# Stick-breaking attention: keep written over the scores in PSUM, behind beta, with three buffers for beta and A

**Trace summary.** One profiled execution on the slowest core, in us unless ns is written; L12 is line 12 of the kernel. 1 busy time (PEld: TensorE's weight loads), 2 busy tenths in 40 slices (PEclk: granted clock), 3 DMA queues, 4 the chain that ended last, 5 costly groups with the idle time before them and its releaser, 6 DMA issues. The chain is left out here.

```text
span 3910.6 us, 59293 instructions
## 1 busy us (share of the span) xinstructions
PE 3280.9 (84%) x21743; PEld 2108.3 (54%) x21744; DVE 1427.0 (36%) x2566; ACT 903.4 (23%) x1979; POOL 961.2 (25%) x828
## 2 busy tenths in 40 slices
PE   5699999999788888877877787996399999899960
PEld 1245454577478777754544443554266666566640
DVE  0130303131256565557878774234111111011126
ACT  0111111111111111136666663322011111111111
POOL 0000000000133333347778773000300000000014
PEclk7799999999789999979889998998699999999985
DMA  7411010101122322210000021334368667946348
GB/s 285 168 41 68 38 64 38 49 33 52 39 72 74 100 92 83 97 54 23 14 12 12 9 89 46 113 117 152 125 251 300 250 227 271 397 163 238 110 159 300
DMA packets 226922, 471.57 MB, mean 121 GB/s; under 512 B 20940, under 2 KB 63588, under 8 KB 225780
## 3 DMA queue, kind: packets, MB, share of 16 engines
q1 hardware_dynamic: 169720, 331.01, 24.0%
q10 hardware_dynamic: 44704, 100.48, 7.1%
q0 software_dynamic: 12384, 38.59, 3.0%
HBM read 354.81 MB, written 115.21 MB: 120 GB/s over the span
## 5 line engine op out<-in xcount | busy, mean ns | idle before, releaser
L593 PE MATMUL p_pm<-hT,w_in 128*128 128x512 f32 (+1 forms) x1600 | 563.5, 515 | 9.7 <-issue 8.1
L1713 POOL TENSOR_TENSOR a_A<-a_prod,a_A 128x512 f32<-128x512 f32 (+4 forms) x328 | 457.3, 1414 | 146.8 <-DVE a_prod L1656 125.5
L593 PEld LDWEIGHTS p_pm<-hT,w_in 128*128 128x128 f32 x1600 | 305.1, 191 | 268.2 <-issue 241.2
L2368 DVE TENSOR_TENSOR e_h_<-e_sg,e_pu 128x128 f32<-128x128 f32 x162 | 46.6, 288 | 830.2 <-PE e_pu L2258 830.2
L2258 PE MATMUL e_pg<-e_wg,e_xT 128*64 128x256 f32 x2592 | 301.8, 386 | 17.2 <-DMA e_wu<-in_w_up 14.8
L2270 PE MATMUL e_py<-e_wd,e_hT 128*64 128x512 f32 x1296 | 313.8, 603 | 0.0
L1534 PE MATMUL a_tr<-ident,a_A 128*128 128x128 f32 (+1 forms) x1104 | 196.3, 306 | 130.8 <-POOL a_A L1713 129.7
L2258 PE MATMUL e_pu<-e_wu,e_xT 128*64 128x128 f32 x5184 | 296.8, 273 | 0.0
L2243 POOL DMA_INDIRECT e_x_<-h_d,e_idx_ x82 | 77.6, 947 | 891.4 <-DVE e_idx_ L2359 891.4
L2258 PEld LDWEIGHTS e_pu<-e_wu,e_xT 128*64 128x64 f32 x5184 | 288.7, 137 | 11.5
L1656 DVE TENSOR_TENSOR_SCAN a_prod<-a_keep,a_prod,a_fresh 128x512 f32<-128x512 f32 (+3 forms) x192 | 255.7, 1351 | 64.0 <-ACT a_keep L1584 63.1
(11 more groups left out here) (317 smaller groups left out, 4158.6 us busy)
## 6 DMA issues: line engine op xcount, KB each, us to landing
e_wg<-in_w_gate SPq DMA_DIRECT2D x32, 2048.0 KB, 9.9
e_wu<-in_w_up SPq DMA_DIRECT2D x32, 2048.0 KB, 15.4
e_wd<-in_w_down SPq DMA_DIRECT2D x32, 2048.0 KB, 17.4
w_ada<-in_w_ada SPq DMA_DIRECT2D x12, 2048.0 KB, 15.5
y_d<-d_zero SPq DMA_DIRECT2D x16, 1536.0 KB
y_d<-e_y_ ACTq DMA_DIRECT2D x162, 128.0 KB, 4.4
w_in<-in_w_in ACTq DMA_DIRECT2D x8, 1796.0 KB, 9.1
conv_d<-conv_out ACTq DMA_DIRECT2D x48, 256.0 KB, 2.0
```

Source lines behind the costliest of these rows:

```text
L593: mm = nc.tensor.matmul(out[:, 0:n], w[:, k, col:col + P], hT[:, k, a:a + n], start=(k == 0), stop=(k == KT - 1))
L1713: G_.tensor_tensor(A[i % 2][e][0:n, 0:W], prod[0:n, head, left + 1:right + 1], beta[i % 2][e][0:n, 0:W], ALU.mult).then_inc(s_a[e], 1)
```

**Old kernel.**

| | before |
|---|---|
| time, median of 3 runs | 3907.5 us (3903.26 to 3912.49) |
| profiled execution: time / span | 3912.38 us / 3910.6 us |
| attention, first keep to last scan begun | 1712.5 to 2377.1 us |
| in 1712 to 2382 us (670 us): TensorE busy | 528.93 us |
| VectorE busy | 514.60 us |
| ScalarE busy | 416.92 us |
| GpSimd busy | 525.93 us |

**Computes.**

```python
def sb_block(q, k, v, q_pos, k_pos):
    z = jnp.einsum('bqhd,bkhd->bhqk', q.astype(f32), k.astype(f32)) * (SB_HEAD_DIM ** -0.5)
    earlier = k_pos[None, :] < q_pos[:, None]
    log_keep = jnp.where(earlier, jax.nn.log_sigmoid(-z), 0.0)
    log_w = jax.nn.log_sigmoid(z) + lax.cumsum(log_keep, axis=3, reverse=True) - log_keep
    a = jnp.where(earlier, jnp.exp(log_w), 0.0)
    return jnp.einsum('bhqk,bkhd->bqhd', a, v.astype(f32))
```

**Patch.** keep has no SBUF tiles any more: ScalarE writes it over the scores in Z, after beta has been read from them. ScalarE's order is beta, keep of e = 0, then beta, keep of e = 1. The next score into a Z tile waits for the scan of keep instead of for beta. beta and A have three buffers, so beta waits for the transposes of three items before instead of two.

```diff
-        two = lambda name: [[g.sb(f"a_{name}{b}{e}", [P, HALF], at=life) for e in range(2)] for b in range(2)]
-        keep, A, AT = (two(n) for n in ("keep", "A", "AT"))
+        A = [[g.sb(f"a_A{b}{e}", [P, HALF], at=life) for e in range(2)] for b in range(3)]
+        AT = [[g.sb(f"a_AT{b}{e}", [P, HALF], at=life) for e in range(2)] for b in range(2)]
...
+        keep = Z
...
                     for e in range(2):
-                        after(pe, s_beta[e], i - 1)
+                        after(pe, s_scan[e], i - 1)
...
-                        tr = nc.tensor.transpose(TR[e][:, k, 0:n], A[i % 2][e][0:n, k * P:(k + 1) * P], g.ident[0:n, 0:n])
+                        tr = nc.tensor.transpose(TR[e][:, k, 0:n], A[i % 3][e][0:n, k * P:(k + 1) * P], g.ident[0:n, 0:n])
...
                 def keeping(i, e):
-                    act.wait_ge(s_z[e], i + 1)
-                    after(act, s_scan[e], i - 1)
+                    act.wait_ge(s_beta[e], i + 1)
...
                 def taking(i, e):
-                    after(act, s_t[e], i - 1)
-                    nc.scalar.activation(beta[i % 2][e][0:n, 0:W], Z[i % 2][e][0:n, 0:W], ACT.Sigmoid, scale=SCALE).then_inc(s_beta[e], 1)
+                    act.wait_ge(s_z[e], i + 1)
+                    after(act, s_t[e], i - 2)
+                    nc.scalar.activation(beta[i % 3][e][0:n, 0:W], Z[i % 2][e][0:n, 0:W], ACT.Sigmoid, scale=SCALE).then_inc(s_beta[e], 1)
...
                     if i < N:
+                        taking(i, 0)
                         keeping(i, 0)
-                        keeping(i, 1)
-                        taking(i, 0)
                     if 0 <= i - 1 < N and not on_dve(i - 1, 0):
                         take(i - 1, 0)
                     if i < N:
                         taking(i, 1)
+                        keeping(i, 1)
                     if 0 <= i - 1 < N:
                         take(i - 1, 1)
...
-                    G_.tensor_tensor(A[i % 2][e][0:n, 0:W], prod[0:n, head, left + 1:right + 1], beta[i % 2][e][0:n, 0:W], ALU.mult).then_inc(s_a[e], 1)
+                    G_.tensor_tensor(A[i % 3][e][0:n, 0:W], prod[0:n, head, left + 1:right + 1], beta[i % 3][e][0:n, 0:W], ALU.mult).then_inc(s_a[e], 1)
```

**Effect.** The edit hardly moved the run time (+0.28%).

The kernel after takes 3919.41 us (median of 10 runs, 3909.32 to 3925.59) against 3908.32 us before: ratio 1.0028, 95% interval 1.0017 to 1.0038. It is 0.28% slower. (The two profiled executions differ by 3.8 us, the medians by 11.1 us.)

A forecast was written before the change was run, and what follows sets the result against it. A new loop through score, transpose, copy and scan was to set the pace at 4.4 us an item instead of GpSimd's 4.18. Loss 32 us less 45 us of hidden GpSimd work gave -13 us: 3894 us, range 3862 to 3932 us.

The forecast's parts named there:

- the ports: Scan and product, both reading SBUF, hold each other up; with keep in PSUM both were expected to run undisturbed.
- the rival forecast: Scan and product go on colliding, 41 us more, no roots hidden: about 3980 us; slower by over 0.2% given 0.30.
- The loop: Wide items: score, transpose, copy, scan, with beta and keep where ScalarE copies, set the pace: 4.4 us an item against 4.18.
- The sum: Whole kernel: 32 us lost less 45 us saved, -13 us, giving 3894 us, 0.3% faster.
- 32 us lost to the loop: Attention items: the longer loop costs some 22 us over 112 wide items and about 10 us over the narrow ones.
- 45 us of GpSimd's work at the ends of turns: GpSimd's roots and gains, 67.1 us, fall into its pauses once products run undisturbed; 45 us counted as saved.
- The narrow items: Narrow attention items: the new loop was to cost about 10 us more over them.

**Why the prediction was wrong.**

The main cause of the measured outcome: the change frees scan and product of each other in SBUF ("the ports"), and gives the gain back through a loop that it closes itself. ScalarE puts keep of e = 1 behind the copy of the item before, and TensorE puts the transposes that this copy needs behind a score that now waits for the scan. Measured in steps from the kernel before, each against runs of it on the same chip: the new order of ScalarE alone, keep left in SBUF, +31.7 us; with the score's wait for the scan as well, +78.2 us; with keep in PSUM, which is the whole change, +11.1 us. Cutting the loop at either link turns the slowdown into a gain: with the transposes of e = 0 ahead of the score the kernel took 3794.45 us, with both copies behind beta and keep 3790.92 us, against 3906.2 us before.

- **The ports: right.** I said that scan and product hold each other up in SBUF and that keep in PSUM frees both. The longest scan fell from 2.32 to 1.29 us, the mean wide product from 1677 to 1179 ns, and putting keep back into SBUF brought scans of 2.31 us back. So the rival forecast, about 3980 us because scan and product go on colliding, falls. The Trainium skill, "SBUF — State Buffer", section "Who interferes with whom", says that a VectorE instruction with two SBUF inputs contends with a GpSimd instruction that reads SBUF, and that one with at most one SBUF input, outside the two-port modes, does not: by that rule, the traces agree.
- **The loop: right in kind, and at the full clock in size.** I named score, transpose, copy, scan, with beta and keep behind ScalarE's copy, and gave it 4.4 us an item. Two wide items at the full clock took 8.60 us, 4.30 us each; over the 77 wide items wholly at the full clock, the mean of the two kinds (copy on VectorE 3.68 us, on ScalarE 5.09 us) is 4.39 us. The gap before showed 4.18 us.
- **The sum: wrong, and the step that failed is the price of the loop: every duration in it was taken at the full clock.** The sum was 32 us lost to the loop less 45 us of GpSimd's work at the ends of turns, -13 us. (22 us of the 32 were 0.22 us on each of 112 wide items, which is 25 us; so it should have read -10 us.) For the wide items that was 22 - 45 = -23 us, and the two profiles show 516.1 to 509.6 us, -6.5 us: the mean wide item after took 4.55 us and not 4.4 us, 0.15 us too much on each of 112, 17 us. The lower clock is enough to account for it, though no run changed the clock alone: the 35 wide items of the kernel after that spent time at 1.2 GHz took some 18 us longer than items of their kind at 2.4 GHz (an estimate from sorting the items of the trace). In one such stretch score and transposes took 3.80 us instead of 2.22 us, and the item 5.00 us instead of 3.74 us. The clock was no lower than before, 0.91 against 0.89 over 1710 to 2260 us; what is new is that TensorE lies on the path twice an item. Before, GpSimd set the pace in such a stretch, busy for all of 2089.2 to 2092.6 us at a granted clock of 0.51; the same sorting gives some 10 us there, for 79 us of wide items at the lower clock against 57 us after.
- **The other terms.** GpSimd's power and gain did leave the path, as forecast: in the nine turns where they fall into wide items, the two items concerned took 5.84 and 5.96 us in the mean before, and 5.19 and 3.77 us after, as long as others of their kind. The narrow items came near their term: 152.2 to 165.8 us, +13.6 against +10. Of the 24 us between the forecast of -13 us and the measured +11.1 us the wide items so make up 16.5 us and the narrow ones 3.6 us; some 4 us stay open, and the two profiled executions lie only 3.8 us apart.
- **What I did not price.** I took the loop as given with the change. It is one of several orders: ScalarE's place for the copy cost 27 us even with keep in SBUF and no wait for the scan (3937.9 us against 3911.18 us with both copies behind beta and keep). The place of keep is worth 67 us inside the loop (+78.2 us with keep in SBUF, +11.1 us in PSUM), and 120 us with both copies behind beta and keep (3911.18 us with keep in SBUF, 3790.92 us in PSUM, where the score still waits for the scan).
- **The third buffer** of beta and A was no term of my sum and was not tried by itself. By the code, its old wait, for the transposes of two items before, is already met when ScalarE comes to it, since the copy of those transposes stands ahead in its order. The runs with keep in SBUF had two buffers.

**What to carry to other kernels.**

When an intermediate moves into the tile it was made from, that tile's next producer waits for the intermediate's last reader; follow that wait through every engine's fixed order, and look for what stands behind it there. Here the moved wait and a copy in the wrong place cost more than the freed scans and products gave, and moving one call in TensorE's order, or two in ScalarE's, took about 3% off the kernel after. A loop that passes through TensorE is to be priced at both clock levels that its rows show: here the lower one is enough to explain the miss in the wide items (18 us by estimate, 17 us missed), though the clock itself had not fallen (0.91 against 0.89).

**What the runs showed of the hardware.**

- GpSimd's small instructions were slower too while keep lay in SBUF: the power over 8 elements a row took 2358 ns before, 1637 ns with keep in PSUM and 2350 ns with keep put back, the gain over 512 elements 2014, 1272 and 2013 ns (means of 16), with no edit to either.
- Scan and product did not exclude each other for their whole length before: undisturbed, two scans of at least 1.20 us and two products of at least 1.09 us are 4.6 us (an estimate from the shortest rows after), and an item took 4.18 us.
- The granted clock differed between orders of the same work. Over 1710 to 2260 us it was 0.89 in the kernel before, 0.91 in the kernel after and 0.96 with either reordering; 35 wide items met the lower level in the kernel after, 7 with the transposes of e = 0 ahead of the score and 9 with both copies behind beta and keep. So cutting the loop gave back clock as well. That both runs came out faster than forecast is mostly the narrow items, which gained 35 and 39 us.
